# Another order of VectorE's steps within an SSD group, with the other engines' orders to match

## Chip, cores and metric

The kernel runs on one core of a Trainium2 chip. The metric is the device time of one execution in microseconds (us), as the median of several runs. A profiled execution of the same program gives the trace, whose times are counted from the start of its span.

## What is computed

One inference step of a two-layer trunk on 512 latent and 128 context tokens of width 1024. Layer 0 mixes by Fourier transforms and short gated convolutions; layer 1, which the change is in, is a bidirectional Mamba-2 SSD mixer with 8 groups of 4 heads. Cut to its core, for one group and one direction:

```python
proj = h @ w_in                                    # z, x, B, C of the group, and dt
xbc  = silu(dwconv3(xbc, conv_w) + conv_b)         # centred, width 3, along tokens
seg  = la_cum[:, :, :, None] - la_cum[:, :, None, :]
decay  = exp(where(causal, seg, -inf))             # per chunk of 128 tokens
y_diag = einsum(decay * (C @ B.T), x * dt)
st     = einsum(B, decay_to_end, x * dt)           # state of each chunk
h_in   = scan(h * chunk_decay + st)                # state that a chunk starts from
y      = y_diag + einsum(C, h_in, exp(la_cum)) + d_skip * x
y      = rmsnorm_per_group(y * silu(z)) * norm_g
out    = y @ w_out
```

The latent tokens are 4 chunks, the context tokens a fifth. Outputs are both token sets after a final norm and the context's final states.

## The kernel before

All matrix products are done in three parts (high by high, high by low, low by high half of each operand), so each weight unit of 128 by 1024 is split by ScalarE (`hi`, line 255) and VectorE (`lo`, line 261) into two tiles before TensorE uses it. TensorE (PE in the profile) runs the layers in turn: layer 0, its output product, then the SSD layer, group by group, then the second output product.

The SSD layer is software-pipelined. A **body** holds the SSD work of group g beside the projections of group g+1. There are eight: a loop of three rounds with two bodies each, one body behind the loop that is written out, and a last one (`LAST`) without projections. The document numbers the first seven 0 to 6; bodies 2 and 4 thus stand right behind a jump of the loop. Each engine goes through its body in the order of a table, `BODY`, which is written out by hand (lines 1220 to 1242); engines meet through semaphores alone. A step's name is its kind and a number (the chunk, unit or state that it is for):

- TensorE: `P`kt projects unit k of the next group, inner tile t (48 matmuls a unit, line 1320); `Z` the gate columns (line 1334); `T` transposes (1346); `CB` the products of C and B (1358); `H` (1351); `S0` to `S2` the chunk states (1369, 1370); `SC0` the context's state (1375); `Y` the outputs (1389 to 1393); `YT` transposes of the normalised output (1399). `P20` waits for `tap0`, since it writes the banks that tap0 reads; `SC0` waits for `hup1`, whose bank it writes; `Y1` waits for `scev0`; `YT0` waits for `yn0`.
- VectorE (DVE): `M` the decay's exponent from a table row (1532, four instructions); `cbm` masks (1539); `G` the second chunk direction's weights added (1544, four instructions) and multiplied by the exponential (1551); `tap` the two outer taps of the convolution (1509, eight instructions, read from PSUM); `fin` its SiLU (1516); `hup` the state update (1555); `yt` (1560), `ya` (1567, 1569), `sz` (1522), `lo`.
- ScalarE (ACT): `cen` the centre tap (1428), `tanh` (1433), `tok` (1447), `hev` (1450), `exp` (1455), `scev` (1460), `sq` (1464), `yn` (1468), `ytev` (1474), `ztanh` (1442), `hi`.
- GpSimd (Pool): `W` (1601), `xw` (1595, two instructions), `hd` (1607, two), `u` (1615 to 1622), `rs` (1625, 1627), `grp`.
- SyncE (SP) issues the transfers in order: `lfb` the table rows that M reads, which waits for the M of the same number (994), `ld` the next group's weights (986), `nst` the new state and the next start state (1662, 1666), `yst` the outputs (1670).

Within a unit k: P fills a PSUM bank pair, cen reads it, tap reads it again and frees it, tanh and fin close the convolution. Within a chunk: M, exp on ScalarE, W on GpSimd, G, then Y; behind Y come yt, u, ya, sq, rs, yn, YT. hd and hup pass the state on: hd needs the hup before it.

Of the kernel before, what the change touches and what calls it, by code (L numbers as in the profile page):

```python
# [59 lines left out]
def build_step(nc, A, outs):  # L60
# [14 lines left out]
    with ctx:  # L75
# [1126 lines left out]
        def groups_copy(pool, g_ssd, g_proj, ps, pp):  # L1202
# [4 lines left out]
            if g_proj is not None:  # L1207
# [11 lines left out]

        BODY = {  # L1220
            "PE": """
                P00 CB0 P01 T0 P02 T1 T2 P03 T3 T4 P04 P05 P06 CB1 H0 S0 P07 P10 P11 P12 P13 P14 P15 P16 P17 S1 P20 S2 SC0 P21 P22
                P23 P24 Y0 Y1 P25 P26 P27 P30 P31 P32 P33 P34 P35 YT0 P36 P37 Y2 Z00 Z01 YT1 Z10 Y3 Z11 Z20 Z21 YT2 Z30 Y4 Z31 Z40
                YT3 Z41 YT4
                """.split(),
            "ACT": """
                tok0 tok1 tok2 exp0 tok3 tok4 exp1 hev0 hi0 cen0 exp2 tanh0 exp3 hi1 cen1 scev0 tanh1 exp4 hi2 cen2 sq0 yn0 ytev0
                tanh2 cen3 sq1 hi3 yn1 tanh3 ztanh0 ytev1 sq2 ztanh1 yn2 ztanh2 ytev2 sq3 yn3 sq4 ztanh3 yn4 ytev3 ztanh4 hi4 ytev4
                hi5
                """.split(),  # L1230
            "DVE": """
                M0 cbm0 M1 G0 cbm1 G1 M2 hup0 tap0 M3 fin0 lo0 hup1 lo1 tap1 hup2 fin1 G2 yt0 M4 G3 ya0 lo2 yt1 tap2 ya1 fin2 tap3
                yt2 G4 sz0 lo3 ya2 yt3 fin3 sz1 sz2 ya3 ya4 sz3 sz4 lo4 lo5
                """.split(),
            "Pool": """
                W0 xw0 W1 grp0 hd0 W2 xw1 W3 hd1 xw2 xw3 hd2 W4 u0 rs0 u1 rs1 u2 rs2 u3 u4 rs3 rs4
                """.split(),
            "SP": """
                lfb0 lfb1 lfb2 lfb3 ld0 ld1 nst0 lfb4 ld2 yst0 yst1 ld3 yst2 yst3 yst4 ld4 ld5
# [722 lines left out]
```

## Time and profile before

| | |
|---|---|
| median of 3 runs | 1208.44 us (1207.91 to 1212.69) |
| the profiled execution | 1208.46 us, its span 1206.5 us |
| TensorE busy | 1134.3 us, 94% of the span |
| VectorE busy | 790.4 us, 66% |
| ScalarE busy | 441.6 us, 37% |
| GpSimd busy | 279.9 us, 23% |

In the timeline, one line is an instruction or a run of equal ones, with the idle time ahead of it and what ended that in square brackets. Matmuls overlap, so a busy share of TensorE is not its peak. The bodies 0 to 6 fill the trace from 611 to 1057 us.

### The profile page before, as it was taken

Reading aid. Unit: us, or ns where it says so; the run is one execution under the profiler, and the core shown is the slowest. Engines: PE = TensorE matmul, PEld = TensorE weight load, DVE = VectorE, ACT = ScalarE, POOL = GpSimd, SP = SyncE. Lnnn points to the kernel's source line nnn. Section 1 sums busy time; section 2 is a strip of 40 time slices with the busy share of each in tenths; the row PEclk is TensorE's granted clock in tenths of the full one; section 3 lists DMA queues with packets and bytes.
Section 4 is the critical chain, followed back from the end, with each engine's and each line's share of the span. In section 5 each row is a group of like instructions: output and inputs, shape, how many; then the busy total and the mean of one; then the engine's idle time right before and its main releaser. Section 6 shows DMA issues by size and latency. Waiting matters only on the chain. (4 is left out here: it accounts for less than half of the span.)

```text
span 1206.5 us, 19283 instructions
## 1 busy us (share of the span) xinstructions
PE 1134.3 (94%) x7179; PEld 1042.9 (86%) x7179; DVE 790.4 (66%) x1385; ACT 441.6 (37%) x846; POOL 279.9 (23%) x422
## 2 busy tenths in 40 slices
PE   6799999999999999999999999998999898978997
PEld 1389999999999998888899988998899898967885
DVE  1553444467666434547779796979797979776454
ACT  3331222121211123235534544453545354544321
POOL 1110000000000000013043533445353535454001
PEclk9899999999999999999999999999999999989999
DMA  8642223154544243314234333434342425272702
GB/s 332 190 145 69 85 87 104 54 180 123 169 127 152 88 162 105 95 35 157 72 101 131 101 112 106 127 102 126 93 122 85 131 76 156 68 268 65 298 26 87
DMA packets 175674, 148.11 MB, mean 123 GB/s; under 512 B 6844, under 2 KB 156708, under 8 KB 175220
## 3 DMA queue, kind: packets, MB, share of 16 engines
q1 hardware_dynamic: 170996, 130.29, 34.8%
q0 software_dynamic: 4608, 16.83, 4.2%
q8 instruction: 51, 0.84, 0.3%
q14 instruction: 19, 0.16, 0.0%
HBM read 134.31 MB, written 12.78 MB: 122 GB/s over the span
## 5 line engine op out<-in xcount | busy, mean ns | idle before, releaser
L261 DVE TENSOR_TENSOR w_lo<-raw_w,w_hi 128x1024 fp32r<-128x1024 f32 x128 | 157.0, 1230 | 94.4 <-ACT w_hi L255 92.8
L290 PE MATMUL PS<-h_hi,w_hi 128*128 128x320 f32 x768 | 177.0, 312 | 6.2 <-DVE h_lo L364 5.2
L290 PE MATMUL PS<-h_lo,w_hi 128*128 128x320 f32 x768 | 175.6, 310 | 0.0
L290 PE MATMUL PS<-h_hi,w_lo 128*128 128x320 f32 x768 | 175.4, 310 | 0.0
L255 ACT ACTIVATE w_hi<-raw_w 128x1024 fp32r<-128x1024 f32 x128 | 134.2, 1051 | 111.3 <-PE PS L290 72.2
L290 PEld LDWEIGHTS PS<-h_hi,w_hi 128*128 128x128 f32 x768 | 128.3, 188 | 11.3 <-issue 4.0
L1320 PE MATMUL PS<-h_hi,w_hi 128*128 128x320 f32 x480 | 118.9, 329 | 12.5 <-DVE big L1509 7.1
L290 PEld LDWEIGHTS PS<-h_hi,w_lo 128*128 128x128 f32 x768 | 129.0, 188 | 0.0
L290 PEld LDWEIGHTS PS<-h_lo,w_hi 128*128 128x128 f32 x768 | 128.9, 188 | 0.0
L1320 PE MATMUL PS<-h_hi,w_lo 128*128 128x320 f32 x480 | 111.4, 314 | 0.0
L1320 PE MATMUL PS<-h_lo,w_hi 128*128 128x320 f32 x480 | 111.1, 313 | 0.0
L1334 PE MATMUL PS<-w_hi,h_hi 128*128 128x256 f32 x320 | 94.2, 294 | 1.1 <-DVE big L1522 1.0
L1320 PEld LDWEIGHTS PS<-h_hi,w_hi 128*128 128x128 f32 x480 | 80.6, 193 | 15.8 <-issue 8.1
L1334 PE MATMUL PS<-w_hi,h_lo 128*128 128x256 f32 x320 | 90.4, 283 | 0.0
L1334 PE MATMUL PS<-w_lo,h_hi 128*128 128x256 f32 x320 | 90.4, 282 | 0.0
L845 DVE SCALAR_TENSOR_TENSOR big<-big,cond 128x1024 f32<-128x1024 f32 x64 | 79.3, 1280 | 12.2 <-DMA big<-in_w_mod_dram 11.2
L1455 ACT ACTIVATE big<-big 128x128 f32<-128x128 f32 x160 | 51.2, 392 | 94.3 <-DVE big L1532 94.3
L1509 DVE SCALAR_TENSOR_TENSOR big<-PS,big 128x319 f32<-128x319 f32 (+3 forms) x256 | 80.2, 374 | 7.7 <-ACT big L1428 6.5
L1532 DVE SCALAR_TENSOR_TENSOR big<-big 128x128 f32<-128x128 f32 x160 | 84.0, 584 | 1.7 <-DMA big<-l_scr 1.7
L1320 PEld LDWEIGHTS PS<-h_lo,w_hi 128*128 128x128 f32 x480 | 82.2, 192 | 0.0
L1320 PEld LDWEIGHTS PS<-h_hi,w_lo 128*128 128x128 f32 x480 | 82.0, 192 | 0.0
L884 POOL DMA_DIRECT2D big<-in_w_mod_dram x16 | 11.6, 725 | 301.8 <-DVE big L845 301.8
(223 smaller groups left out, 2250.2 us busy)
## 6 DMA issues: line engine op xcount, KB each, us to landing
raw_w<-in_fc_w_in_dram SPq DMA_DIRECT2D x48, 512.0 KB, 4.0
raw_w<-in_ssd_w_in_dram SPq DMA_DIRECT2D x48, 512.0 KB, 5.2
big<-l_scr SPq DMA_DIRECT2D x40, 512.0 KB, 4.3
big<-in_w_mod_dram POOLq DMA_DIRECT2D x16, 1024.0 KB, 5.4
raw_w<-in_fc_w_out_dram SPq DMA_DIRECT2D x16, 512.0 KB, 3.4
raw_w<-in_ssd_w_out_dram SPq DMA_DIRECT2D x16, 512.0 KB, 7.9
big<-in_w_mod_dram SPq DMA_DIRECT2D x6, 1024.0 KB, 18.0
y_scr<-big SPq DMA_DIRECT2D x40, 128.0 KB, 1.8
```

The source lines that it names most:

```text
L255: act.activation(w_hi[:, slot, :], raw_w[:, slot, :], ACT.Copy).then_inc(hi_ready, 1)
L261: dve.tensor_tensor(w_lo[:, slot, :], raw_w[:, slot, :], w_hi[:, slot, :].bitcast(F32), ALU.subtract).then_inc(lo_ready, 1)
L290: mm = pe.matmul(PS[:, 2 * pair + s, 0:HALF], w[:, slot, ws], h[:, kt, s * HALF:(s + 1) * HALF], start=(kt == 0 and n == 0), stop=(kt == K ...
L845: ch.tick(dve.scalar_tensor_tensor(out=acc[:, c, :], in0=mod_w[:, t, :], scalar=cond[:, c, (bass.ds(2 * tp + t, 1) if not isinstance(tp, i ...
L884: pool.dma_start(mod_w, src[:, 2 * tp:2 * tp + 2, :]).then_inc(modw_landed, 16)
L1320: mm = pe.matmul(PS[:, 2 * pair + s, 0:HALF], w[:, slot, ws], h[:, kt, s * HALF:(s + 1) * HALF], start=(kt == 0 and j == 0), stop=(kt == K ...
L1334: mm = pe.matmul(PS[:, 2 * pair, 0:256], h[:, kt, t * P:(t + 1) * P], w[:, slot + kt // 4, 256 * (kt % 4):256 * (kt % 4) + 256], start=(kt ...
L1455: e = act.activation(ea[:, r, h, :], ea[:, r, h, :], ACT.Exp, bias=table(gt[:, B.par, :], NLB, 4)[:, k, h:h + 1])
L1509: ins = dve.scalar_tensor_tensor(out=cv_[:, a + off:b + off], in0=src[:, half, a - HALF * half:b - HALF * half], scalar=cpn[:, 4 * k + sid ...
L1532: e = dve.scalar_tensor_tensor(out=ea[:, r, h, :], in0=lfb[:, slot, h, :], scalar=table(tab, DLT, 4)[:, k, h:h + 1], in1=lfb[:, slot, 4 + ...
```

## The change

Five tables of `BODY` differ only in order; no step is added or taken away, and each keeps its waits. `LAST` and the prologue are as they were. VectorE's table and TensorE's are shown; ScalarE's takes `cen0` ahead of `hi0`, `tanh0` ahead of `exp2`, `cen1` ahead of `hi1`, and `exp3` behind `tanh1`; GpSimd's takes `xw1` ahead of `W2` and `W3` behind `hd2`; SyncE's stays.

```diff
             "PE": """
-                P00 CB0 P01 T0 P02 T1 T2 P03 T3 T4 P04 P05 P06 CB1 H0 S0 P07 P10 P11 P12 P13 P14 P15 P16 P17 S1 P20 S2 SC0 P21 P22
+                P00 CB0 P01 T0 P02 T1 T2 P03 T3 T4 P04 P05 P06 CB1 H0 S0 P07 P10 P11 P12 P13 P14 P15 P16 P17 S1 P20 S2 P21 P22 SC0
...
             "DVE": """
-                M0 cbm0 M1 G0 cbm1 G1 M2 hup0 tap0 M3 fin0 lo0 hup1 lo1 tap1 hup2 fin1 G2 yt0 M4 G3 ya0 lo2 yt1 tap2 ya1 fin2 tap3
+                M0 cbm0 M1 G0 cbm1 tap0 hup0 M2 fin0 lo0 hup1 G1 hup2 lo1 tap1 fin1 M3 G2 yt0 M4 G3 ya0 lo2 yt1 tap2 ya1 fin2 tap3
...
```

The first place is VectorE behind `cbm1`, in body 6, which is written out. L1539 is cbm1, L1544 and L1551 are G1, L1532 is M2, L1555 is hup0, and L1509 begins tap0. Before:

```order
595 L1539 TENSOR_TENSOR big<-PS,cst 128x128 x2
596 L1544 SCALAR_TENSOR_TENSOR big<-big 128x128 x4
597 L1551 TENSOR_TENSOR big<-big 128x512
598 L1532 SCALAR_TENSOR_TENSOR big<-big 128x128 x4
599 L1555 TENSOR_TENSOR big<-PS,big 128x512
600 L1509 SCALAR_TENSOR_TENSOR big<-PS,big 128x319
```

And in the change, from the last instruction of tap0; L1516 is fin0, L261 lo0, and the second L1555 hup1:

```order
603 L1509 SCALAR_TENSOR_TENSOR big<-PS,big 128x127
604 L1555 TENSOR_TENSOR big<-PS,big 128x512
605 L1532 SCALAR_TENSOR_TENSOR big<-big 128x128 x4
606 L1516 SCALAR_TENSOR_TENSOR big<-big 128x640
607 L261 TENSOR_TENSOR w_lo<-raw_w,w_hi 128x1024
608 L1555 TENSOR_TENSOR big<-PS,big 128x512
609 L1544 SCALAR_TENSOR_TENSOR big<-big 128x128 x4
610 L1551 TENSOR_TENSOR big<-big 128x512
```

tap0, which now begins in row 596 right behind cbm1, and hup0 come ahead of M2, and G1 stands behind hup1.

The second place is VectorE ahead of `M4` in the same body, where L1555 is hup2, L1516 fin1, L1544 and L1551 G2, L1560 yt0, and the last L1532 M4. Before:

```order
621 L1555 TENSOR_TENSOR big<-PS,big 128x512
622 L1516 SCALAR_TENSOR_TENSOR big<-big 128x640
623 L1544 SCALAR_TENSOR_TENSOR big<-big 128x128 x4
624 L1551 TENSOR_TENSOR big<-big 128x512
625 L1560 TENSOR_TENSOR big<-PS,big 128x512
626 L1532 SCALAR_TENSOR_TENSOR big<-big 128x128 x4
```

In the change, from the last instruction of tap1:

```order
620 L1509 SCALAR_TENSOR_TENSOR big<-PS,big 128x127
621 L1516 SCALAR_TENSOR_TENSOR big<-big 128x640
622 L1532 SCALAR_TENSOR_TENSOR big<-big 128x128 x4
623 L1544 SCALAR_TENSOR_TENSOR big<-big 128x128 x4
624 L1551 TENSOR_TENSOR big<-big 128x512
625 L1560 TENSOR_TENSOR big<-PS,big 128x512
626 L1532 SCALAR_TENSOR_TENSOR big<-big 128x128 x4
```

hup2 has gone from between tap1 and fin1, and M3 (row 622) has come in behind fin1; M4 has the same row number as before.

The third place is TensorE around `SC0` (L1375), between S2 (L1369, L1370) and the projection steps (L1320). Before:

```order
2087 L1369 MATMUL PS<-big 128x256
2088 L1370 MATMUL PS<-big 128x256
2089 L1375 MATMUL PS<-big 128x128 x4
2090 L1320 MATMUL PS<-h_hi,w_hi 128x320 x2
2091 L1320 MATMUL PS<-h_lo,w_hi 128x320 x2
```

In the change:

```order
2087 L1369 MATMUL PS<-big 128x256
2088 L1370 MATMUL PS<-big 128x256
2089 L1320 MATMUL PS<-h_hi,w_hi 128x320 x2
2090 L1320 MATMUL PS<-h_lo,w_hi 128x320 x2
2091 L1320 MATMUL PS<-h_hi,w_lo 128x320 x2
2092 L1320 MATMUL PS<-h_hi,w_hi 128x320 x2
2093 L1320 MATMUL PS<-h_lo,w_hi 128x320 x2
2094 L1320 MATMUL PS<-h_hi,w_lo 128x320 x2
2095 L1375 MATMUL PS<-big 128x128 x4
```

SC0 stands two projection steps, P21 and P22, later.

## Rows read from the trace of the kernel before

**Rows 1.** The page's first part: busy us, share of the span, instructions.

```profile
PE 1134.3 (94%) x7179; PEld 1042.9 (86%) x7179; DVE 790.4 (66%) x1385; ACT 441.6 (37%) x846; POOL 279.9 (23%) x422
```

**Rows 2.** TensorE's waits: who waited for whom, us in total, times, longest us.

```profile
PE PS L1375 <- DVE big L1555: 15.2, 7, 2.3
PE PS L1320 <- DVE big L1509: 7.1, 5, 1.6
```

**Rows 3.** TensorE's timeline, body 3 (P00, P20, SC0, YT0): start us, us, [idle before].

```profile
802.36 0.54 PE L1320 MATMUL PS<-h_hi,w_hi 128*128 128x320 f32 x2
...
823.02 0.56 PE L1320 MATMUL PS<-h_hi,w_hi 128*128 128x320 f32 x2 [1.44 <-DVE big L1509]
...
827.32 1.16 PE L1375 MATMUL PS<-big 128*128 128x128 f32 x8 [2.29 <-DVE big L1555]
...
843.28 0.38 PE L1399 MATMUL PS<-cst,big 128*128 128x128 f32 x2
```

**Rows 4.** TensorE's timeline, body 4: P00 behind the loop's jump, and SC0.

```profile
867.82 0.55 PE L1320 MATMUL PS<-h_hi,w_hi 128*128 128x320 f32 x2 [2.72 <-DVE w_lo L261]
...
890.70 1.16 PE L1375 MATMUL PS<-big 128*128 128x128 f32 x8 [1.85 <-DVE big L1555]
```

**Rows 5.** VectorE's timeline, body 3: M0, G1, M2, M3, hup2, fin1, G2, its product, M4.

```profile
806.47 1.13 DVE L1532 SCALAR_TENSOR_TENSOR big<-big 128x128 f32<-128x128 f32 x4
...
814.71 2.64 DVE L1544 SCALAR_TENSOR_TENSOR big<-big 128x128 f32<-128x128 f32 x4
...
817.99 1.92 DVE L1532 SCALAR_TENSOR_TENSOR big<-big 128x128 f32<-128x128 f32 x4
...
822.88 1.92 DVE L1532 SCALAR_TENSOR_TENSOR big<-big 128x128 f32<-128x128 f32 x4
...
830.78 0.68 DVE L1555 TENSOR_TENSOR big<-PS,big 128x512 f32<-128x512 f32 x1
831.75 0.82 DVE L1516 SCALAR_TENSOR_TENSOR big<-big 128x640 f32<-128x640 f32 x1 [0.29 <-ACT big L1433]
832.49 1.13 DVE L1544 SCALAR_TENSOR_TENSOR big<-big 128x128 f32<-128x128 f32 x4
833.85 0.69 DVE L1551 TENSOR_TENSOR big<-big 128x512 f32<-128x512 f32 x1 [0.22 <-PE PS L1393]
...
835.06 2.94 DVE L1532 SCALAR_TENSOR_TENSOR big<-big 128x128 f32<-128x128 f32 x4
```

**Rows 6.** ScalarE's timeline, body 3: exp4 and yn0.

```profile
838.03 1.28 ACT L1455 ACTIVATE big<-big 128x128 f32<-128x128 f32 x4 [6.32 <-DVE big L1532]
...
842.41 0.51 ACT L1468 ACTIVATE big<-big 128x256 f32<-128x256 f32 x1 [0.98 <-POOL big L1627]
```

**Rows 7.** GpSimd's timeline, body 3: xw2 and xw3.

```profile
821.74 2.39 POOL L1595 TENSOR_TENSOR big<-big 128x256 f32<-128x256 f32 x4
```

**Rows 8.** ScalarE's timeline, body 4: hi0 and cen0.

```profile
879.23 1.06 ACT L255 ACTIVATE w_hi<-raw_w 128x1024 fp32r<-128x1024 f32 x1 [1.15 <-PE PS L1320]
880.20 0.86 ACT L1428 ACTIVATE big<-PS,big 128x640 f32<-128x640 f32 x1
```

**Rows 9.** VectorE's timeline, body 4: cbm1 and M4.

```profile
877.05 0.49 DVE L1539 TENSOR_TENSOR big<-PS,cst 128x128 f32<-128x128 f32 x2 [1.91 <-PE PS L1358]
...
898.43 2.94 DVE L1532 SCALAR_TENSOR_TENSOR big<-big 128x128 f32<-128x128 f32 x4
```

**Rows 10.** SyncE's queue, body 3: the issue of ld0 and ld1.

```profile
825.74 1.39 SPq L986 DMA_DIRECT2D raw_w<-in_ssd_w_in_dram  x2
```

**Rows 11.** The page's transfer issues: count, KB each, median us to landing.

```profile
raw_w<-in_ssd_w_in_dram SPq DMA_DIRECT2D x48, 512.0 KB, 5.2
```

**Rows 12.** Windows behind SC0, bodies 1, 3, 6: PE, PEld, DVE, ACT, POOL, PEclk, DMA.

```profile
698.30:702.30 4.00, 3.98 (x20) 3.98 (x21) 3.96 (x10) 1.46 (x3) 2.11 (x2) 0.65 1.00 287
...
827.30:831.30 4.00, 3.98 (x29) 3.98 (x30) 3.96 (x10) 1.45 (x3) 2.11 (x2) 1.00 1.01 283
...
1015.80:1019.80 4.00, 4.00 (x20) 4.00 (x21) 3.96 (x10) 1.53 (x3) 2.02 (x2) 0.64 0.81 222
```

More of the change, by code:

```diff
@@ L1226, in build_step @@
             "ACT": """
-                tok0 tok1 tok2 exp0 tok3 tok4 exp1 hev0 hi0 cen0 exp2 tanh0 exp3 hi1 cen1 scev0 tanh1 exp4 hi2 cen2 sq0 yn0 ytev0
+                tok0 tok1 tok2 exp0 tok3 tok4 exp1 hev0 cen0 hi0 tanh0 exp2 cen1 hi1 scev0 tanh1 exp3 exp4 hi2 cen2 sq0 yn0 ytev0
                 tanh2 cen3 sq1 hi3 yn1 tanh3 ztanh0 ytev1 sq2 ztanh1 yn2 ztanh2 ytev2 sq3 yn3 sq4 ztanh3 yn4 ytev3 ztanh4 hi4 ytev4
@@ L1235, in build_step @@
             "Pool": """
-                W0 xw0 W1 grp0 hd0 W2 xw1 W3 hd1 xw2 xw3 hd2 W4 u0 rs0 u1 rs1 u2 rs2 u3 u4 rs3 rs4
+                W0 xw0 W1 grp0 hd0 xw1 W2 hd1 xw2 xw3 hd2 W3 W4 u0 rs0 u1 rs1 u2 rs2 u3 u4 rs3 rs4
                 """.split(),
```

## The prediction

> **What bounds the kernel now.** I read the engine shares first: TensorE (PE) is busy for 94% of the span, VectorE for 66% [rows 1], so only what makes PE wait, or slows its clock, can move the time. Then PE's list of waits, which says what the change can win. In the seven SSD bodies that are not the last (I number them 0 to 6), PE waits in two places: before P20, for VectorE's tap0 (7.1 us in five bodies), and before SC0, for VectorE's hup1 (15.2 us in seven) [rows 2]. That is 22.3 us of 1206.5. The timelines of two bodies show the pattern. In body 3, PE stands 1.44 us before P20 and 2.29 us before SC0, and its next place of interest, YT0 at 843.28, has no wait [rows 3]. Bodies 0, 1, 3, 5 and 6 look like this; I call them late bodies, since VectorE is behind PE in them. Bodies 2 and 4 stand behind the loop's jump, in which PE stood for 2.72 us before P00 in body 4 [rows 4]. VectorE went on meanwhile, so in these early bodies there is no wait for tap0 and only 1.85 us before SC0 [rows 4].
>
> The reader is to see one more thing in body 3. VectorE works from M0 at 806.47 to the end of M4 at 838.00 (835.06 + 2.94) and stands idle for only 0.29 and 0.22 us in the second half of it [rows 5]. Behind M4 hangs a chain on ScalarE: exp4 starts at 838.03, then come hi2, cen2 and sq0 in this order, GpSimd's rs0, and yn0, which ends at 842.92 (842.41 + 0.51) [rows 6]. YT0 needs yn0. So the end of M4 is followed 4.92 us later by the release of YT0, and PE came to YT0 0.36 us after it, that is with about 0.32 us to spare once the 0.04 us of a handover are taken off. PE's waits at P20 and SC0 are thus what keeps PE in step with a VectorE that has no idle time ahead of YT0.
>
> **What the change removes.** With tap0 right behind cbm1, P20 finds tap0 long done, and SC0, two projection steps (P21, P22) later and with hup1 earlier, finds hup1 done. Both waits go: 3.73 us in a late body, 1.85 in an early one. PE then comes to YT0 that much sooner. Whether that is kept is settled by what is late next, and that is yn0.
>
> **What VectorE does until then.** The steps between M0 and the end of M4 are the same set in both orders: M0 to M4, G0 to G2, both cbm, tap0, tap1, fin0, fin1, lo0, lo1, hup0 to hup2, yt0. None is removed and none moves behind M4. So M4's end moves by three things only.
>
> First, idle time. fin1 waited 0.29 us behind hup2, which took 0.68 (0.60 until the next could start) [rows 5]. hup2 now goes ahead of tap1, so nothing stands between tap1 and fin1 while ScalarE makes tanh1: 0.29 + 0.60 = 0.89 us. The 0.22 us before G2's product, a wait for Y0, goes. Net +0.38.
>
> Second, collisions with GpSimd. M and G take 1.13 us when GpSimd rests (M0), 1.92 beside two GpSimd instructions (M3 beside part of the four of xw2 and xw3), 2.64 beside three (G1), 2.94 for M4 beside W4 and u0 [rows 5, 7]. Before, G1, M2 and M3 cost 2.64 + 1.92 + 1.92 = 6.48. Now M3 comes behind fin1, where GpSimd has nothing to do: 1.13. G1 comes behind hup1, which releases hd2's two instructions: 1.92. M2 comes behind hup0, which releases hd1 with xw2 and xw3 behind it, a run of six: 2.64, between 1.92 and 2.94. Sum 5.69, so -0.79. The Trainium skill, page "SBUF — State Buffer", section "Who interferes with whom", says that a VectorE instruction with two SBUF inputs and a GpSimd instruction that reads SBUF block each other fully, the first to issue going first. The stretched rows agree with it.
>
> Third, fin0, lo0 and lo1 ran with GpSimd at rest and will now meet xw2, xw3 and W3. One GpSimd instruction of that run takes 2.39 / 4 = 0.60 us [rows 7]. If each of the three waits for one: 1.8; if none does: 0. No row shows it; I take the middle, 0.9.
>
> M4's end in a late body: +0.38 - 0.79 + 0.9 = +0.49. Bounds: 0.38 - 1.51 + 0 = -1.13, and 0.38 + 0.23 + 1.8 = +2.4 (M2 at 2.94 and G1 at 2.64 make 6.71). With 0.32 us to spare, YT0 comes 0.17 us later than before: **a late body gains nothing**, and PE stands 3.73 + 0.17 = 3.9 us before YT0.
>
> **The early bodies lose.** tap0 needs cen0, which needs the last matmul of P07. In body 4, hi0 followed that matmul at 879.23; cen0 takes its place (0.86 us) [rows 8], so tap0 starts at about 880.1, 12.3 us behind P00 at 867.82. In body 3 it takes G1's place behind cbm1 at 814.71, 12.35 us behind P00 at 802.36 [rows 3, 5]. So VectorE's lead is lost: in body 4 it ends cbm1 at 877.54 [rows 9], and where it went on with G1 at once it will stand for 2.6 us. From tap0 on both kinds run alike, and M4 ends 35.64 (838.00 - 802.36) + 0.49 = 36.13 us behind P00. Before, body 4 had it at 901.37 (898.43 + 2.94) [rows 9], 33.55 behind P00. So +2.58 for M4, +2.3 for YT0 with the 0.32 to spare. Bounds, from the late body's: +0.6 to +4.2. PE stands 1.85 + 2.3 = 4.1 us before YT0.
>
> **The other moves cost nothing, with cover.** cen0 before hi0 puts hi0 0.86 us later; lo0, which needs it, comes over 5 us after. SC0 loses its wait and gains two projection steps, so it comes no later than before, and scev0 with it. On SyncE, lfb3 waits for M3, now some 8 us later, and behind it stand ld0, ld1 and nst0. hi2 needs ld0's weights. Before, ld0 was issued at 825.74, 0.94 us after M3's end (822.88 + 1.92), and such a load lands 5.2 us after issue [rows 5, 10, 11]: 6.1 us. In the new order M3 ends where G2 starts, and from G2's start to M4's were 835.06 - 832.49 - 0.22 (the wait that goes) = 2.35 us; with M4's 2.94 and 1.2 for exp4, ScalarE reaches hi2 6.5 us after M3 [rows 5, 6]. The load is in time by 0.4 us; if not, hi2 holds up cen2, sq0 and so YT0 (a rival below).
>
> **The clock.** In the 4 us from the start of SC0, the granted clock was 0.65 in body 1 and 0.64 in body 6, that is for part of it at the lower level of 1.2 GHz, and 1.00, 2.4 GHz, in the other five, of which body 3 stands here [rows 12]. Before each, PE had stood for 2.3 us at most [rows 2]. What a fall costs: 4 x 0.35 = 1.4 us of PE's work. Two of seven waits were followed by one. The new ones, of 3.9 and 4.1 us in one piece, are longer than any of these; that they are followed more often is an estimate. I take six of seven: 4 more, +5.6 us. Bounds: none of seven (-2.8), all (+7.0). PE paces everything behind YT0, so nothing hides it.
>
> **Sum.** 5 x 0.17 + 2 x 2.3 = +5.4 for the waits, +5.6 for the clock: +11.0 on the profiled execution's 1208.46 (its span is 1206.5) gives 1219.5. The median of the runs is 1208.44, so no further step is needed. The prologue, the last body and all outside the SSD loop keep their order.
>
> **Rivals.**
> - The wait moves, but the clock falls no more often than before: +5.4, 1213.9. For it: five waits of about 2 us that were followed by nothing [rows 12]. Against it: the new waits are nearly twice as long.
> - Faster: M4 ends earlier, since collisions vanish. If it ended 3.4 us sooner in every body, all 22.3 us and two falls (2.8) would be won: 1183. The bound of -1.13 for M4's end speaks against so much: at that bound a late body gains 1.45 us, an early one loses 0.6: 5 x 1.45 - 2 x 0.6 = 6.05 us, and with falls as before 1202.4. It decides from M2 and G1 at 1.9 or less with no wait of fin0, lo0 and lo1.
> - Slower still, by collisions: each of M2's four instructions waits for one GpSimd instruction, 1.13 + 4 x 0.60 = 3.5 in place of 2.64: +0.86 in seven bodies, +6.0, 1225.5. G1 at 2.64 beside a run of GpSimd work is the row for it. This is what the rule of the Trainium skill's page "SBUF — State Buffer", section "Who interferes with whom", would do here if the two engines took turns strictly.
> - Slower by the queue: ld0 lands later than 6.5 us after M3, as nst0's four transfers follow it at once. Each 1 us beyond costs 7 us, so 1226.5 for 1 us. It decides from a landing time of 5.6 us where 5.2 is the median [rows 11].
> - The change doesn't do what it says, P20 and SC0 still wait: 1208 to 1210. The order speaks against it.
>
> **How the numbers follow.** 0.5% either way (1202.4 to 1214.5) is about what a measurement of this kernel tells from no change. My forecast 0.52, nearly all above 1214.5; clock as before 0.20, of which 0.16 within; faster mechanism 0.16, of which 0.12 below 1202.4; collisions 0.06 and queue 0.04, all slower; no effect 0.02. Together faster 0.12, within 0.27, slower 0.61. The range reaches down into the second and third case, 1206, and up to the queue's and the collisions', 1228.
>
> **What would show it.** Right: no wait at L1320 for L1509 or at L1375 for L1555 in the seven bodies; a new wait of PE at L1399 (YT0) for ScalarE's yn0 of 3 to 4.5 us in each; VectorE idle some 2.6 us before tap0 in bodies 2 and 4; a granted clock well under 1.00 in the 4 us behind most YT0; late bodies as long as before apart from that. Wrong: a wait before YT0 under 2.5 us (then M4's collisions are mis-sized), a wait of ScalarE's hi2 for a transfer (the queue), or granted clocks at 1.00 behind YT0.

## The result, and the profile after

| | before | after |
|---|---|---|
| median of the runs | 1209.15 us (1207.91 to 1212.69) | 1229.45 us (1225.09 to 1230.16) |
| profiled execution, its span | 1208.46, 1206.5 | 1229.39, 1227.4 |
| TensorE busy | 94% | 93% |

The change makes the kernel slower: a ratio of 1.0146, with an interval of 1.0121 to 1.017. The forecast was 1219.5, that is +11.0 us on the profiled execution: the direction was right, but the two profiled executions lie 20.9 us apart. On 1208.46 the ratio gives 1226.1, which is inside the range of 1206 to 1228; it lies there because the range was stretched upwards for the rivals of the queue and of the collisions, not because the sum was near. The page's first line is the counterpart of [rows 1], and TensorE's two greatest waits between 611 and 1085 us are that of [rows 2] (who waited for whom, us in total, times, longest).

```profile
PE 1143.5 (93%) x7179; PEld 1053.1 (86%) x7179; DVE 791.0 (64%) x1385; ACT 443.5 (36%) x846; POOL 282.2 (23%) x422
...
PE PS L1399 <- ACT big L1468: 34.9, 7, 5.6
PE PS L1320 <- DVE w_lo L261: 3.3, 1, 3.3
```

The waits of P20 for tap0 and of SC0 for hup1, 22.3 us in all, are gone. A single wait stands in their place, YT0 for yn0, in all seven bodies: 34.9 us. TensorE's timeline of body 3 (start us, us, [idle before]) is to be read beside [rows 3]: P00, SC0 with no idle time, YT0.

```profile
811.26 0.54 PE L1320 MATMUL PS<-h_hi,w_hi 128*128 128x320 f32 x2
...
833.83 1.05 PE L1375 MATMUL PS<-big 128*128 128x128 f32 x8
...
853.01 0.69 PE L1399 MATMUL PS<-cst,big 128*128 128x128 f32 x2 [4.94 <-ACT big L1468]
```

VectorE's timeline of the same body, beside [rows 5]: M2, fin0, lo0, G1, lo1, fin1, M3, G2 and, behind its product and yt0, M4.

```profile
826.68 2.21 DVE L1532 SCALAR_TENSOR_TENSOR big<-big 128x128 f32<-128x128 f32 x4
828.82 1.23 DVE L1516 SCALAR_TENSOR_TENSOR big<-big 128x640 f32<-128x640 f32 x1
829.98 1.63 DVE L261 TENSOR_TENSOR w_lo<-raw_w,w_hi 128x1024 fp32r<-128x1024 f32 x1
...
832.13 1.85 DVE L1544 SCALAR_TENSOR_TENSOR big<-big 128x128 f32<-128x128 f32 x4
...
835.23 1.69 DVE L261 TENSOR_TENSOR w_lo<-raw_w,w_hi 128x1024 fp32r<-128x1024 f32 x1
...
840.25 0.83 DVE L1516 SCALAR_TENSOR_TENSOR big<-big 128x640 f32<-128x640 f32 x1 [0.88 <-ACT big L1433]
840.99 1.13 DVE L1532 SCALAR_TENSOR_TENSOR big<-big 128x128 f32<-128x128 f32 x4
842.04 1.13 DVE L1544 SCALAR_TENSOR_TENSOR big<-big 128x128 f32<-128x128 f32 x4
...
844.42 2.94 DVE L1532 SCALAR_TENSOR_TENSOR big<-big 128x128 f32<-128x128 f32 x4
```

M4 ends 36.10 us behind P00 (844.42 + 2.94 - 811.26), where it was 35.64 before. What follows M4 has changed too. These are SyncE's issues of ld0 with ld1 (L986) and of nst0 (L1662) in body 3, beside [rows 10], then ScalarE's exp4, hi2 and yn0, beside [rows 6], and last the page's line on these loads, beside [rows 11].

```profile
843.07 1.54 SPq L986 DMA_DIRECT2D raw_w<-in_ssd_w_in_dram  x2
844.70 2.83 SPq L1662 DMA_DIRECT2D out_dram<-big  x2
...
847.39 1.28 ACT L1455 ACTIVATE big<-big 128x128 f32<-128x128 f32 x4 [3.95 <-DVE big L1532]
849.29 1.06 ACT L255 ACTIVATE w_hi<-raw_w 128x1024 fp32r<-128x1024 f32 x1 [0.62 <-DMA raw_w<-in_ssd_w_in_dram]
...
852.45 0.51 ACT L1468 ACTIVATE big<-big 128x256 f32<-128x256 f32 x1 [0.93 <-POOL big L1627]
...
raw_w<-in_ssd_w_in_dram SPq DMA_DIRECT2D x48, 512.0 KB, 5.6
```

hi2 is ready to go when exp4 ends, at 848.67, and stands until 849.29 for ld0's weights, a wait that the kernel before did not have. In body 4, tap0 shows the other forecast wait, for cen0:

```profile
891.42 2.55 DVE L1509 SCALAR_TENSOR_TENSOR big<-PS,big 128x319 f32<-128x319 f32 x8 [2.69 <-ACT big L1428]
```

Last, the granted clock. These are windows of 4 us from the start of YT0 in bodies 0, 1, 3 and 6 (us, TensorE's busy time and instructions, granted clock, the transfers' share and GB/s).

```profile
651.79:655.79 4.00, 4.00 (x15) 0.50 0.56 163
717.62:721.62 4.00, 4.00 (x17) 0.58 0.71 200
...
853.01:857.01 4.00, 4.00 (x15) 0.50 0.65 182
...
1052.39:1056.39 4.00, 4.00 (x17) 0.62 0.36 129
```

Bodies 2, 4 and 5 read 0.50 as well: behind every one of the seven stands TensorE works at the lower level of 1.2 GHz for most or all of four microseconds. In the same place of before, bodies 0, 1, 3 and 6 read 1.00.

**Where the 21 us are.** Each body can be cut in two at YT0. The table gives the time from the first matmul of P00 to YT0, and from YT0 to the next P00 (in body 6, to the first matmul of CB0 in the last body), taken from the starts in TensorE's timeline.

| body | before: P00 to YT0 | after | before: YT0 to next | after |
|---|---|---|---|---|
| 0 | 40.61 | 41.38 | 21.58 | 23.55 |
| 1 | 42.45 | 42.28 | 24.59 | 26.63 |
| 2 | 40.39 | 42.86 | 21.58 | 24.14 |
| 3 | 40.92 | 41.75 | 24.55 | 26.02 |
| 4 | 38.83 | 41.38 | 21.59 | 24.05 |
| 5 | 40.90 | 42.09 | 21.58 | 23.43 |
| 6 | 42.52 | 42.41 | 27.87 | 28.93 |
| sum | 286.6 | 294.2 | 163.3 | 176.8 |

Up to YT0 the change costs 7.5 us, behind it 13.4; outside these bodies the two kernels differ by less than 1 us. Bodies 1 and 6 of before are 1.6 us longer than bodies 3 and 5, since the clock fell in them [rows 12]. Without these two falls (3.2 us) the waits alone cost 7.5 + 3.2 = 10.7 us. The second part holds the same work in both, at a lower clock in the change.

One more fall stands in both kernels and cancels in their difference: at the start of body 2, behind a jump of the loop, where TensorE had stood for 2.75 us before and for 3.28 us in the change. These are windows of 6 us there, before and then in the change:

```profile
741.00:747.00 6.00, 6.00 (x37) 0.76 0.91 262
...
744.20:750.20 6.00, 5.95 (x33) 0.72 0.92 263
```

It makes body 2 some 1.6 us longer in each (before, 40.39 us up to YT0 against 38.83 in body 4, where no fall follows the jump; in the change, 38.4 us without the stand at YT0 against 36.8 in the other six).

### The profile page after: what moved, and what is told of

It is laid out like the page before. It is cut to its first block and busy times, and to the rows that moved or that the text cites. A ratio compares the mean times of both kernels' runs of the same rounds, so it can differ in the third digit from the quotient of the medians.

```text
span 1227.4 us, 19295 instructions
## 1 busy us (share of the span) xinstructions
PE 1143.5 (93%) x7179; PEld 1053.1 (86%) x7179; DVE 791.0 (64%) x1385; ACT 443.5 (36%) x846; POOL 282.2 (23%) x422
## 5 line engine op out<-in xcount | busy, mean ns | idle before, releaser
L261 DVE TENSOR_TENSOR w_lo<-raw_w,w_hi 128x1024 fp32r<-128x1024 f32 x128 | 163.4, 1280 | 98.0 <-ACT w_hi L255 96.3
L290 PE MATMUL PS<-h_hi,w_hi 128*128 128x320 f32 x768 | 177.4, 312 | 5.9 <-DVE h_lo L364 5.2
L290 PEld LDWEIGHTS PS<-h_hi,w_hi 128*128 128x128 f32 x768 | 128.6, 189 | 10.9 <-issue 4.0
L1320 PE MATMUL PS<-h_hi,w_hi 128*128 128x320 f32 x480 | 122.9, 338 | 5.4 <-DVE w_lo L261 3.3
L1320 PE MATMUL PS<-h_lo,w_hi 128*128 128x320 f32 x480 | 113.3, 318 | 0.0
L1320 PE MATMUL PS<-h_hi,w_lo 128*128 128x320 f32 x480 | 113.3, 318 | 0.0
L1509 DVE SCALAR_TENSOR_TENSOR big<-PS,big 128x319 f32<-128x319 f32 (+3 forms) x256 | 80.2, 375 | 22.6 <-ACT big L1428 21.4
L1320 PEld LDWEIGHTS PS<-h_hi,w_hi 128*128 128x128 f32 x480 | 83.3, 198 | 7.2 <-issue 5.9
L1320 PEld LDWEIGHTS PS<-h_lo,w_hi 128*128 128x128 f32 x480 | 84.1, 197 | 0.0
L1320 PEld LDWEIGHTS PS<-h_hi,w_lo 128*128 128x128 f32 x480 | 83.8, 196 | 0.0
L1532 DVE SCALAR_TENSOR_TENSOR big<-big 128x128 f32<-128x128 f32 x160 | 77.5, 544 | 1.4 <-DMA big<-l_scr 1.4
```

The costliest lines, as they stand in the source:

```text
L261: dve.tensor_tensor(w_lo[:, slot, :], raw_w[:, slot, :], w_hi[:, slot, :].bitcast(F32), ALU.subtract).then_inc(lo_ready, 1)
L290: mm = pe.matmul(PS[:, 2 * pair + s, 0:HALF], w[:, slot, ws], h[:, kt, s * HALF:(s + 1) * HALF], start=(kt == 0 and n == 0), stop=(kt == K ...
L1320: mm = pe.matmul(PS[:, 2 * pair + s, 0:HALF], w[:, slot, ws], h[:, kt, s * HALF:(s + 1) * HALF], start=(kt == 0 and j == 0), stop=(kt == K ...
L1509: ins = dve.scalar_tensor_tensor(out=cv_[:, a + off:b + off], in0=src[:, half, a - HALF * half:b - HALF * half], scalar=cpn[:, 4 * k + sid ...
L1532: e = dve.scalar_tensor_tensor(out=ea[:, r, h, :], in0=lfb[:, slot, h, :], scalar=table(tab, DLT, 4)[:, k, h:h + 1], in1=lfb[:, slot, 4 + ...
```

## Experiments

All ratios are against the kernel before on the same chip, whose median lay between 1210.4 and 1211.8 us there; the changed kernel's own ratio is 1.0146. A table that is written on one line moves the lines behind it up by two to five: YT0 is L1399 in one and L1394 in another.

**TensorE's order alone.** The kernel before with TensorE's new table.

```diff
-S1 P20 S2 SC0 P21 P22 P23 P24 Y0
+S1 P20 S2 P21 P22 SC0 P23 P24 Y0
```

> The kernel before with TensorE's new order alone (SC0 behind P22). Theory (what TensorE wins is taken back where VectorE is next needed): the stand before SC0 shrinks by about 1.8 us, the one before P20 stays at 1.4 in the five late bodies, and some 1.3 to 1.5 us come back before Y0, for hup2, which still stands behind tap1; a stand before YT0 stays under 1 us; fewer low clocks, since no piece is longer than 1.5 us: 1203 to 1208 us. Rival (TensorE's order is what moved the wait to YT0): stands of 3 us or more before YT0 and 1212 us or more.

Measured: 1207.56 us, ratio 0.9976 (0.996 to 0.9991). TensorE's waits between 611 and 1060 us:

```profile
PE PS L1387 <- DVE big L1553: 8.9, 7, 1.3
PE PS L1318 <- DVE big L1507: 7.1, 5, 1.6
...
PE PS L1373 <- DVE big L1553: 2.7, 5, 0.6
```

P20's wait stays at 7.1 us, SC0's 15.2 become 2.7, and Y0 now waits 8.9 us for hup2: 18.7 us in seven bodies, in shorter pieces. The clock behind YT0 reads 1.00 in all seven bodies. TensorE's part of the change is a small gain, so the loss lies in the other tables.

**TensorE's order undone.** The changed kernel with TensorE's table of before.

```diff
-S1 P20 S2 P21 P22 SC0 P23 P24 Y0
+S1 P20 S2 SC0 P21 P22 P23 P24 Y0
```

> The changed kernel with TensorE's table of before (SC0 ahead of P21), all else as changed. Theory (YT0's release hangs on VectorE's and ScalarE's orders and the load, PE's order only sets where PE stands): stands at YT0 of 4.4 to 5.6 us as in the change, none at P20, under 0.5 us at SC0, a time within 0.4% of the change's (1224 to 1234). Rival (PE's new order is part of the loss, since it brings PE to YT0 in one piece): stands split between SC0 and YT0, the clock falls less, 1215 to 1222.

Measured: 1229.86 us, ratio 1.0159 (1.0134 to 1.0183).

```profile
PE PS L1397 <- ACT big L1466: 30.6, 7, 5.3
```

There is no wait at P20 or SC0 in the list. YT0's stands, 4.0 to 5.3 us, are 4.3 us shorter in sum than in the change, a little below what was expected, but the clock behind them is as low (0.50 to 0.56) and the time is the same within the intervals. With the other four tables as they are, it makes no difference to the time where SC0 stands.

**YT0 two steps later.** The changed kernel, with YT0 behind P37.

```diff
-P33 P34 P35 YT0 P36 P37 Y2
+P33 P34 P35 P36 P37 YT0 Y2
```

> The changed kernel with one step of TensorE's order moved: YT0 stands behind P37 instead of P35. Theory: VectorE's chain up to yn0 sets how long TensorE must stand in a body (about 5 us), wherever it stands; standing in one piece is what is followed by the low clock. So the stand before YT0 falls from 4.4 to 5.6 us to about 3, some 1 us each comes back before Y2 and YT2, the sum per body stays near 5, but the granted clock behind YT0 is 1.00 in most bodies: 1217 to 1222 us. Rival (the clock does not hang on the piece's length, and what is lost is the waits alone): granted clock as in the changed kernel, 1227 to 1231 us.

Measured: 1228.2 us, ratio 1.015 (1.0121 to 1.018). The wait gets shorter, and a second one, of Y2, comes up:

```profile
PE PS L1397 <- ACT big L1466: 22.6, 7, 3.9
PE PS L1387 <- ACT big L1472: 5.3, 7, 0.8
```

Yet nothing is won. The expectation missed: the clock in the 4 us behind YT0 still read between 0.50 and 0.71 in every body. P36 and P37 come ahead of YT0, but yn0 sets when YT0 ends, and all that hangs on YT0 comes as late as before.

**The loads first.** The changed kernel, with ld0 and ld1 issued ahead of lfb3, which waits for M3.

```diff
-lfb0 lfb1 lfb2 lfb3 ld0 ld1 nst0
+lfb0 lfb1 lfb2 ld0 ld1 lfb3 nst0
```

> The changed kernel with SyncE's order altered: ld0 and ld1 are issued ahead of lfb3, so they no longer wait for M3. Theory (the queue term): ScalarE's hi2, which waited 0.25 to 0.6 us for ld0's weights, waits no more, and the stand before YT0 shrinks by 0.4 to 0.9 us in each of seven bodies: 1223 to 1227 us. Rival (the weights are not what holds hi2, VectorE's M4 alone sets yn0): 1228.5 to 1230.5 us and the same stands.

Measured: 1225.24 us, ratio 1.0121 (1.009 to 1.0152). TensorE's first wait, and ScalarE's exp4 and hi2 in body 3:

```profile
PE PS L1399 <- ACT big L1468: 29.8, 7, 4.3
...
845.19 1.28 ACT L1455 ACTIVATE big<-big 128x128 f32<-128x128 f32 x4 [3.95 <-DVE big L1532]
846.37 1.04 ACT L255 ACTIVATE w_hi<-raw_w 128x1024 fp32r<-128x1024 f32 x1
```

hi2 follows exp4 at once, and the stands of YT0, which were between 4.4 and 5.6 us, are 4.2 or 4.3 in all seven: 5.1 us less in sum (34.9 - 29.8). That is what the late load cost; hi2's waits for its weights in the change, 0.15 to 1.27 us a body, add up to 4.7. From P00 to YT0 the seven bodies take 287.5 us, 6.6 less than in the change. The other 1.6 us are not the load: at the start of body 2, where the change reads 0.72, the clock is at 1.00 here.

```profile
743.70:749.70 6.00, 6.00 (x46) 1.00 0.76 203
```

The clock behind YT0 stays at 0.50 in each body.

**Work in part of the stand.** The changed kernel with 20 transposes of the identity, which nothing reads, ahead of YT0 and behind yt0 and ya0 of the same chunk.

```diff
+if k == 0 and B.proj:
+    pe.wait_ge(gz_done, b0 + 1)
+    for _ in range(20):
+        pe.transpose(PS[:, 6, 256:384], ident, ident)
 pe.wait_ge(yn_done, b0 + k + 1)
```

> The changed kernel, in which TensorE, once ya0 is done, does 20 transposes of a constant (about 2.2 us) into a part of a PSUM bank that nobody reads, ahead of YT0's wait. Nothing of the result changes. Theory: YT0 starts as late as before after M4, since yn0 sets it, but TensorE no longer stands in one piece of 4.4 to 5.6 us, and the granted clock behind YT0 is 1.00 in most bodies; what the low clock cost, 8 to 12 us, comes back: 1217 to 1222 us. Rival (the low clock behind YT0 costs nothing, since the other engines pace what follows): 1228 to 1231 us with the clock at 1.00.

Measured: 1223.57 us, ratio 1.0114 (1.0084 to 1.0144). On 1208.4 us the ratio gives 1222.2, between theory and rival. It was a partial cure, since the transposes have to wait themselves, 13.4 us in seven bodies, and YT0 still waits in two:

```profile
PE PS L1400 <- DVE big L1573: 13.4, 7, 1.9
...
PE PS L1403 <- ACT big L1472: 1.6, 2, 1.3
```

In the 6 us from the first transpose of body 0 the clock still read 0.72; in the 4 us behind YT0 it read 0.98 or 1.00 in four bodies and 0.82 to 0.85 in three. The next kernel fills the whole stand.

**Work in the whole stand.** 46 matmuls in unread columns of the bank that P30 to P37 write, with nothing to wait for.

```diff
+if k == 0 and B.proj:
+    for _ in range(46):
+        pe.matmul(PS[:, 2 * ((B.np + 3) % 2), HALF:512],
+                  w_hi[:, B.unit(3)[1], 0:P], h_hi[:, 0, 0:192],
+                  start=False, stop=False)
 pe.wait_ge(yn_done, b0 + k + 1)
```

> The changed kernel, with 46 extra matmuls of 192 columns right behind P35, ahead of YT0, in the seven bodies (some 4.3 us of work, into columns that nothing reads): PE no longer stands before YT0 but works there, and YT0 comes no later. It takes the clock apart from the wait. Theory (the stands cost 34.9 us in place of 22.3, and the rest of the loss is the clock, which falls for 6.8 us behind each stand): granted clock at 1.00 around YT0 in all seven, stand at YT0 under 1.2 us, time 1215 to 1219. Rival (the clock costs only the 5.6 us that was forecast, the waits are larger than they look): 1223 to 1225.

Measured: 1220.22 us, ratio 1.0064 (1.0041 to 1.0086); on the 1208.4 us of the kernel before, the ratio gives 1216.2, inside what the theory expected. The clock from the start of these matmuls to behind YT0, in windows of 6.5 us in bodies 0 and 3 (here with all five engines, the clock third from the end):

```profile
647.50:654.00 6.50, 6.50 (x58) 6.50 (x57) 6.40 (x17) 4.34 (x11) 2.67 (x5) 1.00 1.13 313
...
842.50:849.00 6.50, 6.50 (x58) 6.50 (x57) 6.38 (x16) 4.22 (x11) 2.76 (x5) 1.00 1.09 292
```

All seven read 1.00, and YT0 to the next P00 takes 163.8 us in sum, within 0.5 us of before (163.3) and 12.9 less than in the change. YT0 comes no earlier. So nearly all of the 13.4 us behind YT0 are the clock, and they come from TensorE's standing ahead of it.

**Both repairs.** The loads first, and 38 such matmuls.

```diff
-lfb0 lfb1 lfb2 lfb3 ld0 ld1 nst0
+lfb0 lfb1 lfb2 ld0 ld1 lfb3 nst0
...
+if k == 0 and B.proj:
+    for _ in range(38):
+        pe.matmul(PS[:, 2 * ((B.np + 3) % 2), HALF:512],
+                  w_hi[:, B.unit(3)[1], 0:P], h_hi[:, 0, 0:192],
+                  start=False, stop=False)
```

> The changed kernel with both repairs: ld0 and ld1 ahead of lfb3 (no wait of hi2 for its weights), and 38 extra matmuls of 192 columns before YT0 (4.2 us of work at 0.11 us each, where the stand was 4.25 us), so that the clock has no stand in front of it. Theory (the loss is a sum of three: YT0's stand +4.4 us as it is with the early loads, the load's wait +6.6, the clock behind YT0 +13.0 less the two falls of before, 3.2): +1.2 us against the kernel before, a ratio of 0.999 to 1.004, clock at 1.00 behind YT0 in all seven. Rival (the three overlap, or something else in the new order costs too): a ratio of 1.006 or more.

Measured: 1217.12 us, ratio 1.0045 (1.0029 to 1.0061), between the two. Two thirds of the loss are gone. Bodies 0, 1, 3, 5 and 6 take 41.0 to 41.1 us from P00 to YT0. Bodies 2 and 4 take 43.9 and 42.6, 4.4 us more in sum than with the loads alone, and the cause is seen behind the loop's jumps. These are the clocks of 6 us in bodies 2 and 4 of this kernel:

```profile
739.00:745.00 6.00, 5.31 (x22) 0.50 0.85 247
872.00:878.00 6.00, 6.00 (x36) 0.72 0.92 262
```

The stands at the jumps, 2.8 and 3.1 us, are followed by a low clock here. In the kernel with the loads alone they were 2.3 us at most, and both places read 1.00; the kernel before has one such fall, in body 2. The theory had no term for this. Another 1.4 us lie behind YT0, with 0.3 to 0.7 us more than before in bodies 0 to 5 and 0.8 less in body 6; their cause is open.

**G1 ahead of tap0 again.** The changed kernel, with one step of VectorE moved back.

```diff
-G0 cbm1 tap0 hup0 M2 fin0 lo0 hup1 G1 hup2
+G0 cbm1 G1 tap0 hup0 M2 fin0 lo0 hup1 hup2
```

> The changed kernel, with G1 back right behind cbm1, ahead of tap0; all else as changed. Theory (in bodies 2 and 4 VectorE's lead is lost in the wait for cen0): VectorE's idle time of 2.7 us before tap0 goes there, the stand at YT0 in bodies 2 and 4 falls by 0.9 us or more, to 3.6 or less, while in the others it stays within 0.5 us and P20 or S2 waits some 1 us again; 1226 to 1232. Rival (the early bodies' loss lies behind tap0, not before it): the stand in bodies 2 and 4 stays within 0.4 us of what it was; 1228 to 1232.

Measured: 1234.2 us, ratio 1.0185 (1.0157 to 1.0213); on 1208.4 us the ratio gives 1230.8, which both theory and rival allow, so the stands decide. VectorE's tap0 in body 4, and TensorE's two greatest waits:

```profile
892.72 2.55 DVE L1508 SCALAR_TENSOR_TENSOR big<-PS,big 128x319 f32<-128x319 f32 x8 [0.26 <-ACT big L1427]
...
PE PS L1398 <- ACT big L1467: 30.9, 7, 5.6
PE PS L1368 <- POOL big L1594: 6.7, 5, 1.4
```

The 2.69 us of idle time before tap0 are 0.26 with G1 in them, and YT0 stands 3.37 and 2.90 us in bodies 2 and 4 in place of 4.44 and 4.53. So the early bodies did lose VectorE's lead in the wait for cen0. In the late bodies S2 now waits 6.7 us for GpSimd's xw2: hd1 stands ahead of it and waits for hup0, which comes behind G1 and tap0 again. The whole is no faster.

**M4 off the chain.** M4 behind ya0, exp4 behind yn0, W4 behind rs0, and the loads first.

```diff
-... tanh1 exp3 exp4 hi2 cen2 sq0 yn0 ytev0
+... tanh1 exp3 hi2 cen2 sq0 yn0 exp4 ytev0
...
-... G2 yt0 M4 G3 ya0 lo2
+... G2 yt0 G3 ya0 M4 lo2
...
-... W3 W4 u0 rs0 u1
+... W3 u0 rs0 W4 u1
...
-lfb0 lfb1 lfb2 lfb3 ld0 ld1 nst0
+lfb0 lfb1 lfb2 ld0 ld1 lfb3 nst0
```

> The changed kernel, with M4 behind ya0 on VectorE, exp4 behind yn0 on ScalarE, W4 behind rs0 on GpSimd, and ld0 and ld1 ahead of lfb3: M4 and exp4 leave the chain that YT0 waits for. Theory (the end of M4 sets YT0): the stand at YT0 falls from 4.3 us, which the earlier loads alone gave, to 2.0 to 2.8 us, the clock falls for a shorter time or less often, time 1209 to 1217. Rival (another chain, ya0 and u0 or cen2, is as late): the stand stays at 3.6 us or more, 1221 to 1226.

Measured: 1217.24 us, ratio 1.0052 (1.0027 to 1.0076). VectorE's ya0 (two instructions) and M4, GpSimd's rs0 (two) and TensorE's YT0 in body 3:

```profile
841.36 0.42 DVE L1564 TENSOR_TENSOR big<-PS,big 128x256 f32<-128x256 f32 x1
841.81 0.43 DVE L1566 TENSOR_TENSOR big<-big 128x256 f32<-128x256 f32 x1
842.15 1.14 DVE L1529 SCALAR_TENSOR_TENSOR big<-big 128x128 f32<-128x128 f32 x4
...
842.85 0.21 POOL L1622 TENSOR_TENSOR big<-big,eps_col 128x1 f32<-128x1 f32 x1 [2.29 <-ACT big L1461]
843.15 1.68 POOL L1624 TENSOR_TENSOR big<-big,half_neg 128x1 f32<-128x1 f32 x1
...
845.42 0.44 PE L1396 MATMUL PS<-cst,big 128*128 128x128 f32 x2 [3.59 <-ACT big L1465]
```

M4 now starts where ya0 ends, and YT0 comes 40.40 us behind P00, 0.7 us sooner than with the loads first alone: M4 no longer sets YT0. But the stand fell to 3.6 us, not to 2.0 to 2.8. Two things took its place. ya0 waits for G3, which stands ahead of it on VectorE, and G3's four instructions took 2.52 us beside GpSimd's u0, where they take 1.12 in the changed kernel. And rs0's second instruction, of one column, took 1.68 us beside the end of M4 and the lo2 behind it, where it takes 0.55 in the changed kernel. So two new collisions stand in for the old one. The time fits the theory (on 1208.4 us the ratio gives 1214.7), the stand the rival (3.6).

**All five tables in another order**, against the kernel before. What the timelines and the first of these runs pointed to is put together (its order was set before the result with M4 off the chain was known): the loads ahead of lfb3, M4 and exp4 off YT0's chain, fin1 behind tap2 and G3 behind ya0 so that yt0 and ya0 come sooner, SC0 and YT0 where their sources are done.

```diff
 PE
-... S1 P20 S2 SC0 P21 P22 P23 P24 Y0 Y1 P25 P26 P27 ... P33 P34 P35 YT0 P36 P37 Y2 ...
+... S1 P16 P17 P20 S2 P21 P22 P23 P24 Y0 P25 P26 SC0 P27 Y1 ... P33 YT0 P34 P35 P36 P37 Y2 ...
 ACT
-tok0 tok1 tok2 exp0 tok3 tok4 exp1 hev0 hi0 cen0 exp2 tanh0 exp3 hi1 cen1 scev0 tanh1 exp4 hi2 cen2 sq0 yn0 ytev0 ...
+tok0 tok1 tok2 exp0 tok3 hi0 cen0 hev0 tok4 exp1 tanh0 cen1 hi1 exp2 scev0 hi2 tanh1 cen2 sq0 yn0 exp3 ytev0 exp4 ...
 DVE
-M0 cbm0 M1 G0 cbm1 G1 M2 hup0 tap0 M3 fin0 lo0 hup1 lo1 tap1 hup2 fin1 G2 yt0 M4 G3 ya0 lo2 yt1 tap2 ya1 ...
+cbm0 M0 M1 G0 cbm1 M2 G1 hup0 tap0 lo0 fin0 hup1 tap1 hup2 M3 lo1 yt0 G2 ya0 M4 yt1 tap2 fin1 lo2 ya1 G3 ...
 Pool
-W0 xw0 W1 grp0 hd0 W2 xw1 W3 hd1 xw2 xw3 hd2 W4 u0 rs0 u1 rs1 ...
+W0 xw0 W1 hd0 xw1 W2 xw2 hd1 hd2 xw3 grp0 W3 u0 rs0 u1 rs1 W4 ...
 SP
-lfb0 lfb1 lfb2 lfb3 ld0 ld1 nst0 lfb4 ld2 yst0 yst1 ld3 yst2 yst3 yst4 ld4 ld5
+lfb0 ld0 lfb1 ld1 lfb2 ld2 ld3 nst0 yst0 lfb3 yst1 yst2 ld4 ld5 yst3 yst4 lfb4
```

> Another order of all five tables, against the kernel before: G1 behind M2, hup0 ahead of tap0, hup1 and hup2 around tap1, M3 behind them, M4 behind ya0, exp3 and exp4 behind yn0, W4 behind rs1, SC0 behind P26, YT0 behind P33, ld0 to ld3 ahead of lfb3, lfb4 last. Theory (PE's waits at P20, SC0 and YT0 are all there is to win, and the chain to YT0 is long only through M4, exp4 and the loads): stands of PE in the bodies under 0.5 us, no low clock in them but at the loop's jumps, 1185 to 1197. Rival (VectorE meets GpSimd more often, so that its end of the chain slips): stands of 1.5 us or more at P20 or YT0, 1203 to 1215.

Measured: 1188.73 us, ratio 0.9804 (0.9783 to 0.9825): faster than both kernels. TensorE's waits between 611 and 1040 us, and the clock behind YT0 in body 3:

```profile
PE PS L1315 <- issue: 7.5, 2, 3.9
...
PE PS L1315 <- DVE big L1504: 1.0, 1, 1.0
PE PS L1384 <- DVE big L1550: 0.7, 2, 0.5
...
828.80:832.80 4.00, 4.00 (x30) 1.00 0.37 110
```

No YT0 waits, P20 waits once (1.0 us, more than the theory's 0.5), Y0 twice; what is left is mostly the two jumps of the loop (7.5 us). YT0 comes 35.6 us behind P00 in body 3. Which of the moves carries most of this was not taken apart.

## Why the prediction was right in direction and short in size

- **The waits at P20 and SC0 vanish**: right, all of them.
- **VectorE's path to M4**: the sum was right, +0.46 against +0.49 forecast, and the idle time with it: fin1 stands 0.88 us, 0.89 was forecast. Two sizes inside it were wrong and made up for each other. M2, G1 and M3 took 2.21 + 1.85 + 1.13 = 5.19 us, not 5.69. fin0, lo0 and lo1 took 1.23, 1.63 and 1.69, where the first took 0.81 and the other two 1.21 before: 1.32 us more, not 0.9. The prediction also had lo1 beside a resting GpSimd before, which it was not: lo1 ran from 827.20 to 828.41 and hd2 from 827.35, and there hd2 was the one to stretch (2.11 us, where hd1's two took 1.19) and lo1 kept its 1.21. The rival that each of M2's four instructions waits for GpSimd (3.5 us) has no support: 2.21. M2 had ended (828.89) before xw3's two instructions began, so what it would take beside all six was not tried.
- **The early bodies lose VectorE's lead**: right. tap0 stood 2.69 us (2.6 forecast), and with G1 back it stood 0.26 and YT0's stand fell by 1.1 and 1.6 us.
- **Terms of the waits**: with the load out of the way they hold. The stands at YT0, forecast at 3.9 and 4.1 us, were 4.4 to 5.6 in the change and are 4.2 or 4.3 in the kernel with the loads first. From P00 to YT0, the kernel with the loads first takes 41.08 us in body 3 (+0.16; +0.17 forecast) and 41.08 in body 4 (+2.25; +2.3 forecast). Over the seven bodies, with the clock's falls of before taken off (3.2 us in bodies 1 and 6, 1.6 behind the jump of body 2), it is 287.5 - 286.6 + 3.2 + 1.6 = +5.7 us, for +5.4 forecast.
- **The step that failed: "The load is in time by 0.4 us."** Its two ends were right: ld0 was issued 0.95 us behind M3's end (843.07 - 842.12; 0.94 forecast), and ScalarE was ready for hi2 6.55 us behind it (6.5 forecast). The load itself was taken at 5.2 us, the median of 48 loads [rows 11], and hi2 started 6.2 us after the issue. The load's own time in this place could have been read from the kernel before, though nothing waited for it there. This is the transfer line for its issue in body 3 of before, and then the issue of nst0 there:

```profile
raw_w<-in_ssd_w_in_dram SPq DMA_DIRECT2D x1, 512.0 KB, 5.5
...
829.23 0.91 SPq L1662 DMA_DIRECT2D out_dram<-big  x2
```

In bodies 0 to 5 of before it took 5.3 to 6.1 us; with 0.94 us ahead of the issue, 5.5 us leaves 0.1 us to spare and not 0.4. In the change it took 5.7 to 6.5 us in these bodies. Behind ld1's issue nst0's now follows within 0.1 us (844.70), where 2.1 us lay between them in body 3 of before; that this is why the load took longer was argued in the prediction and not measured. The wait cost 5.1 us. It stood there as a rival with a small chance (0.04), and a wait of hi2 for a transfer was named as a sign of being wrong.
- **The term that was mis-sized: the clock.** Falls were taken at 1.4 us each, six of seven. They came in all seven, and cost 13.4 / 7 = 1.9 us each. The 1.4 came from windows with a mean of 0.65 [rows 12], in which TensorE ran at full clock for a part; behind YT0 the windows read 0.50 to 0.62. Less the two falls of before (3.2 us) that is +10.2, for +5.6 forecast. The kernel with work in the stand shows that it is the clock and that the stand brings it: 1.0146 becomes 1.0064.

So 5.7 for the waits, 5.1 for the load and 10.2 for the clock make 21.0 us, where the bodies lost 20.9. Of the forecast 11.0, the waits were right, the load was missing, and the clock was 4.6 us short.

## What to carry to other kernels

Two short waits that keep an engine in step with its source are not a gain in sight: if the next consumer has only 0.3 us to spare, taking them away joins them into one longer wait, and on this chip the longer one also brought the clock down for the work behind it. Where an order is rewritten, look up each load that the move brings closer to its reader, and price it by its own place and neighbours rather than by a median over the kernel. Look for the load's own row in the kernel before, even where nothing waits for it yet. What helped here was to shorten the chain to the late consumer, but not by one link: with M4, exp4 and the loads off yn0's chain YT0 still stood 3.6 us, and only the new order of all five tables left it no wait. Which of its moves are needed is not shown.

## What the runs showed of the hardware that was not expected

- Equal stands were not followed by equal clocks. With M4 late, YT0 stood 3.54 to 3.60 us in all seven bodies, and the 4 us behind it read 0.50 in two of them and 0.59 to 0.65 in the other five. Behind the loop's jumps of the kernel before, a stand of 2.72 us was followed by 1.00 over 6 us (body 4, [rows 4]) and one of 2.75 by 0.76 (body 2); one of 2.80 was followed by 0.50 in the kernel with both repairs.
- A GpSimd instruction on a single column can take three times its time beside VectorE: 1.68 us in place of 0.55 in rs0, in each of the seven bodies. And the stretch goes both ways: in body 3 of the change the four instructions of xw2 and xw3 took 4.00 us in place of 2.39 [rows 7], beside the end of M2, fin0 and lo0, and of these fin0 took 1.23 in place of 0.81 and lo0 1.63 in place of 1.21:

```profile
828.09 4.00 POOL L1595 TENSOR_TENSOR big<-big 128x256 f32<-128x256 f32 x4
```
